# A hybrid decoder layer on eight cores: transposes moved from the DMA queue to TensorE, and a reordered start and end

### What is the reference?

```python
h = rms_norm(x, norm_w)                       # x: (8, 2048, 1024) float32
a_q, a_k, a_v, a_gate, b_q, b_k, b_v, b_gate, b_low, m_a, m_b = split(h @ w_in)
# mixer a: rotary, sliding window of 128 with sinks, 16 heads of 64, 2 kv heads
q, k = rope(a_q, positions), rope(a_k, positions)   # [x1 cos - x2 sin, x2 cos + x1 sin]
o_a = sliding_window_attention(q, k, a_v, sinks) * silu(a_gate)
y_a = o_a @ w_a_proj
# mixer b: gated linear attention, 4 heads, keys 128, values 256
log_a = log_sigmoid(b_low @ gate_up + gate_bias) / 16
b = cumsum(log_a)                             # within a chunk
q_e, k_e = b_q * 128**-0.5 * exp(b), b_k * exp(-b)
o_b = causal(q_e @ k_e.T) @ v + q_e @ state   # state: decayed sum of k_s^T v
o_b = rms_norm(o_b, b_out_norm_w) * silu(b_gate)
y_b = o_b @ w_b_proj
x = x + (sigmoid(m_a) * y_a + sigmoid(m_b) * y_b) @ w_out
return rms_norm(x, final_norm_w)
```

### What was edited?

DMA transposes are gone: KE and OB of every group are transposed by TensorE into PSUM, ScalarE copies KE's to KTOK, VectorE reads OB's from PSUM. The first q weights are laid out and loaded in halves of 256 columns, with a wait for each half. The norm weights and the first positions are loaded as one row each, on ScalarE's queue, and spread over the partitions by matmuls with ones. The rotary partner of the second q unit is made by matmuls in a PSUM tile of its own turn (SW). The second half of the angle tables is computed in five places instead of two. The last block is squared whole; the block before it is multiplied by the norm weights on VectorE and scaled on ScalarE.

```diff
-    o = [("Q", 0), ("KV", 0), ("Q", 1)]
+    o = [("Q", 0), ("KV", 0), ("Q", 1), ("SW", 1)]
...
+            def features_q(u, w, src):
+
+                claim(u)
+                p = bank(u)
+                for c in range(4):
+                    if u[1] < 2 and c % 2 == 0:
+                        e.wait_ge(sw[("q", u[1])] if c == 0 else s["dqh%d" % u[1]], 16)
+                    for k in range(8):
+                        m = e.matmul(p[:, c * 256:(c + 1) * 256], lhsT=w[:, c // 2, k, (c % 2) * 128:(c % 2) * 128 + 128],
+                                     rhs=src[:, k, :], start=(k == 0), stop=(k == 7))
+                m.then_inc(s["p_Q"], 1)
...
+            def swap_second():
+
+                u = ("SW", 1)
+                e.wait_ge(s["v_rqB"], 2)
+                claim(u)
+                for j in range(2):
+                    m = e.matmul(bank(u)[:, 512 * j:512 * j + 512], lhsT=swap_f, rhs=RQB[:, 2 * j:2 * j + 2, :], start=True, stop=True)
+                m.then_inc(s["p_swap"], 1)
+
+            e.wait_ge(s["dnw"], 16)
+            for j in range(2):
+                m = e.matmul(bigs[0][:, 512 * j:512 * j + 512], lhsT=ones_f[0:1, :], rhs=nw_row[:, 512 * j:512 * j + 512],
+                             start=True, stop=True)
+            m.then_inc(s["p_nw"], 1)
+            e.wait_ge(s["v_tab"], 1)
+            e.matmul(pk4[:], lhsT=ones_f[0:1, :], rhs=pos_row, start=True, stop=True).then_inc(s["p_pos"], 1)
...
-                if g == 0:
-                    kT(g)
+                kT(g)
...
-                if g == 0 or not nxt:
-                    obT(n0)
+                obT(n0)
...
-                if g == 0 or not nxt:
-                    obT(n1)
+                obT(n1)
...
-                if g == 0 or g == NG - 1:
-                    e.wait_ge(s["p_ob"], (0 if g == 0 else 2) + b + 1)
-                else:
-                    e.wait_ge(s["dob%d" % b], 16 * g)
+                e.wait_ge(s["p_ob"], n + 1)
...
-            c_fin(2 * m)
             c_fin_last()
...
+                e.activation(out=JK[:], in_=xt(n), func=AF.Square, accum_out=small[:, 33:34]).then_inc(s["a_csq"], 1)
+
+            def c_fin_before():
+
+                e.wait_ge(s["g_rc"], NBLK - 1)
+                e.wait_ge(s["v_xw"], 1)
+                e.activation(out=XW, in_=XW, func=AF.Copy, scale=small[:, 36:37]).then_inc(s["a_fin"], 1)
...
+            def wload_q(u, half):
+                dst = WS[0][:, u].rearrange("p k c -> p (k c)")[:, 2048 * half:2048 * half + 2048]
...
             x_load(0)
-            e.dma_start(out=normw, in_=norm_w).then_inc(s["dnw"], 16)
             x_load(1)
             e.dma_start(out=cst_sb[:], in_=cst).then_inc(s["dconst"], 16)
-            e.dma_start(out=pos_in[0].bitcast(I32), in_=pos[0]).then_inc(s["dpos0"], 16)
             x_load(2)
             x_load(3)
-            swap_q(1)
             e.dma_start(out=pos_in[1].bitcast(I32), in_=pos[1]).then_inc(s["dpos1"], 16)
             x_load(4)
             x_load(5)
```

More of the change, by code:

```diff
@@ L29 @@
 SEM_NAMES = (
-    "dx0 dx1 dx2 dconst dpos0 dpos1 dnw dgup dlate dlow dkv dtab dcs0 dcs1 dsw dswk dkT dob0 dob1 dhs0 dhs1 dhs2 dhs3 dh0 dh1 dh2 dh3 "
+    "dx0 dx1 dx2 dconst dpos0 dpos1 dnw dgup dlate dlow dkv dqh0 dqh1 dtab dcs0 dcs1 dsw dswk dhs0 dhs1 dhs2 dhs3 dh0 dh1 dh2 dh3 "
     "dys0 dys1 dyl0 dyl1 dxb0 dxb1 dxb2 dxb3 dst0 dst1 "
-    "p_hT p_swap p_Q p_KV p_GA p_MA p_YA p_sc p_pv p_oT p_LOW p_GK p_QE p_KE p_V p_GB p_MB p_YB p_OUT "
+    "p_hT p_nw p_pos p_swap p_Q p_KV p_GA p_MA p_YA p_sc p_pv p_oT p_LOW p_GK p_QE p_KE p_V p_GB p_MB p_YB p_OUT "
     "p_att p_kT p_o p_inc p_ob "
-    "v_set v_tab v_var v_h v_rqB v_rqA v_rkB v_kv v_msk v_den v_rec v_on v_sga v_oT v_ya "
-    "v_spl v_low v_gup v_scan v_qe v_ke v_atm v_vo v_ob v_sgb v_inc v_obT v_yb v_mrg v_cadd v_vc v_fin "
-    "a_tab a_sinkexp a_sq a_hT a_exp a_tga a_tma a_gk a_ln a_dec a_eb a_enb a_V a_kT a_sqo a_tgb a_tmb a_csq "
+    "v_set v_nw v_tab v_var v_h v_rqB v_rqA v_rkB v_kv v_msk v_den v_rec v_on v_sga v_oT v_ya "
+    "v_spl v_low v_gup v_scan v_qe v_ke v_atm v_vo v_ob v_sgb v_inc v_obT v_yb v_mrg v_cadd v_xw v_vc v_fin "
+    "a_tab a_sinkexp a_sq a_hT a_exp a_tga a_tma a_fin a_gk a_ln a_dec a_eb a_enb a_V a_kT a_sqo a_tgb a_tmb a_csq "
     "g_set g_sel g_rs g_T g_K g_rso g_S g_mrg g_rc"
@@ L90 @@
 FIRST_EXPLICIT = PLACE[("LOW", 0)]
-FREED_BY = {"Q": "v_rqA", "KV": "v_kv", "GA": "v_sga", "MA": "a_tma", "YA": "v_ya", "LOW": "v_low",
+FREED_BY = {"Q": "v_rqA", "SW": "g_T", "KV": "v_kv", "GA": "v_sga", "MA": "a_tma", "YA": "v_ya", "LOW": "v_low",
             "QE": "v_qe", "KE": "v_ke", "V": "a_V", "GB": "v_sgb", "MB": "a_tmb", "YB": "v_yb", "OUT": "v_cadd"}
@@ L160, in build @@
         neghalf = sb("neghalf", [128, 4], F32)
-        OBT = [sb("obt%d" % i, [128, 8, 128], BF16) for i in range(2)]
         epsb = sb("epsb", [128, 1], F32)
@@ L181, in build @@
         OS = [RO[:, 1536 + 512 * i:2048 + 512 * i].rearrange("p (b c) -> p b c", b=2) for i in range(2)]
+        WQ = WS[0][:].rearrange("p u k c -> p u (k c)").rearrange("p u (h k c) -> p u h k c", h=2, k=8)
         r1b = R1[:].bitcast(BF16)
@@ L186, in build @@
         KE = r1b[:, 2, 0:1024].rearrange("p (h t) -> p h t", h=4)
-        KTOK = r1b[:, 2, 1024:2048].rearrange("p (h b d) -> p h b d", h=4, b=2)
+        KTOK = r1b[:, 2, 1024:2048].rearrange("p (b h d) -> p b h d", b=2, h=4)
         C = R2[:, 0:2, :].rearrange("p a (h n) -> p (a h) n", h=2)
@@ L192, in build @@
         F1 = CS[:].rearrange("p a b t -> p (a b) t")
+        XW = CS[:].rearrange("p a b t -> p (a b t)")
         ATT = RO[:, 0:512].rearrange("p (h i) -> p h i", h=4)
@@ L210, in build @@
         swap_f = F0[:, 512:640]
+        nw_row, pos_row = R1[0:1, 1, :], R1[0:1, 2, 0:512]
         setup = WS[4][:].rearrange("p u k c -> p (u k c)").bitcast(F32)
@@ L288, in Q @@
                 g, u = q // 2, q % 2
-                if g == 0:
-                    weights("q", u)
                 if q in (0, 2):
                     e.wait_ge(s["a_hT"], q + 2)
-                features(("Q", q), WS[0][:, u], hr(g), "p_Q")
+                if q == 0:
+                    e.wait_ge(s["v_nw"], 1)
+                features_q(("Q", q), WQ[:, u], hr(g))
             def KV(g):
@@ L479, in inc @@
                 if pair == 0:
-                    if n < 2:
-                        e.wait_ge(s["a_kT"], 1)
-                    else:
-                        e.wait_ge(s["dkT"], 16 * (n // 2))
+                    e.wait_ge(s["a_kT"], n // 2 + 1)
                 else:
@@ L487, in inc @@
                     h = 2 * pair + hh
-                    m = e.matmul(pk4[:, hh * 256:(hh + 1) * 256], lhsT=KTOK[:, h, n % 2, :],
+                    m = e.matmul(pk4[:, hh * 256:(hh + 1) * 256], lhsT=KTOK[:, n % 2, h, :],
                                  rhs=VB[n % 3][:, h * 256:(h + 1) * 256], start=True, stop=True)
@@ L530, in tensor_program @@
                             GA(2 * g)
+                        else:
+                            swap_second()
                     elif sl == 1:
@@ L655, in h @@
                 c = j % 4
-                e.scalar_tensor_tensor(out=HB[j % 2], in0=X3[j % 3], scalar=small[:, 8 + c:9 + c], in1=normw,
+                w = bigs[0][:] if j < 2 else normw
+                e.scalar_tensor_tensor(out=HB[j % 2], in0=X3[j % 3], scalar=small[:, 8 + c:9 + c], in1=w,
                                        op0=ALU.mult, op1=ALU.mult).then_inc(s["v_h"], 1)
@@ L663, in angles_a, with turns @@
                 tab = s["v_tab"]
-                e.wait_ge(s["dpos%d" % half], 16)
                 if half == 0:
                     e.wait_ge(s["dconst"], 16)
-                e.tensor_copy(out=ang, in_=pos_in[half].bitcast(I32)).then_inc(tab, 1)
-                e.wait_ge(tab, base + 1)
-                e.tensor_scalar(out=ang, in0=ang, scalar1=invf_sb, scalar2=None, op0=ALU.mult).then_inc(tab, 1)
+                    e.wait_ge(s["p_pos"], 1)
+                    src = pk4[:]
+                else:
+                    e.wait_ge(s["dpos1"], 16)
+                    e.tensor_copy(out=ang, in_=pos_in[1].bitcast(I32)).then_inc(tab, 1)
+                    e.wait_ge(tab, base + 1)
+                    src = ang
+                e.tensor_scalar(out=ang, in0=src, scalar1=invf_sb, scalar2=None, op0=ALU.mult).then_inc(tab, 1)
                 e.wait_ge(tab, base + 2)
                 e.tensor_scalar(out=uu, in0=ang, scalar1=1.0 / (2.0 * math.pi), scalar2=None, op0=ALU.mult).then_inc(tab, 1)
+            def turns(half):
+                base = 11 * half
+                uu, ki = tt[1], tt[2]
+                tab = s["v_tab"]
                 e.wait_ge(tab, base + 3)
@@ L682, in angles_b @@
                 C2 = TWO_PI - C1
-                PI_LO = 3.1415925
-                ang, uu, ki, rr, rc = tt[0:5]
+                ang, uu, rr = tt[0], tt[1], tt[3]
                 tab = s["v_tab"]
@@ L691, in angles_b, with cosine @@
```

(111 more changed lines are left out.)

### Where does the old version spend its time?

The page is one execution under the profiler, slowest core; times in us unless marked ns, Lnnn a source line. Parts: engine busy times, 40 slices in busy tenths (PEclk is TensorE's granted clock), DMA queues, the critical chain, the costliest instruction groups (busy, mean ns, idle before and its releaser), DMA issues.

```text
span 720.5 us, 16147 instructions; the slowest of 8 cores (719.0 to 722.3 us)
## 1 busy us (share of the span) xinstructions
PE 674.4 (94%) x6157; PEld 540.1 (75%) x6174; DVE 438.7 (61%) x685; ACT 268.8 (37%) x414; POOL 195.3 (27%) x196
## 2 busy tenths in 40 slices
PE   1768999999999999999999999999999999999995
PEld 0546788888888888877988858778587685886872
DVE  5548776767678675664554484564756556555655
ACT  3214644344443443235422452223623225233131
POOL 4123122130403121130150522604216034151321
PEclk9998999999999999999999999999999999999999
DMA  8999714239523232389998213404242032321332
GB/s 202 167 233 192 186 53 132 95 99 214 137 86 110 66 103 86 91 188 167 194 184 150 45 45 118 103 33 108 83 117 74 31 103 59 109 69 45 117 103 88
DMA packets 52873, 82.58 MB, mean 115 GB/s; under 512 B 24411, under 2 KB 26971, under 8 KB 52798
## 3 DMA queue, kind: packets, MB, share of 16 engines
q1 hardware_dynamic: 41822, 59.87, 28.8%
q0 software_dynamic: 10976, 21.69, 19.5%
HBM read 71.91 MB, written 17.56 MB: 124 GB/s over the span
## 4 chain that ended last, share of the span: by engine, by line
PE 85%; DMA 6%; DVE 4%; issue 2%; ACT 1%; SPq 1%; POOL 0%; DVEq 0%; POOLq 0%; ACTq 0%
PE bigA L266 28%; PE bigB L266 28%; PE bigA L276 7%; PE bigB L276 7%; DMA x<-x 2%; PE ps L317 2%; DMA ws<-w_units 2%; PE pk L329 2%; PE tp L340 1%; DMA r<-r 1%; PE ps L471 1%; PE pk L488 1%; PE ps L473 1%; PE tp L284 1%; PE bigB L301 1%
## 5 line engine op out<-in xcount | busy, mean ns | idle before, releaser
L266 PE MATMUL bigA<-hR,ws 128*128 128x256 bf16 x1536 | 176.9, 274 | 5.9 <-DMA ws<-w_units 5.9
L266 PE MATMUL bigB<-hR,ws 128*128 128x256 bf16 x1536 | 177.3, 274 | 0.0
L266 PEld LDWEIGHTS bigA<-hR,ws 128*128 128x128 bf16 x1536 | 149.3, 98 | 26.0 <-issue 7.4
L266 PEld LDWEIGHTS bigB<-hR,ws 128*128 128x128 bf16 x1536 | 149.3, 98 | 19.8 <-issue 1.5
L1133 ACT ACTIVATE ra<-ps 128x1024 bf16<-128x1024 f32 x60 | 61.3, 1022 | 75.9 <-PE ps L317 75.9
L1367 POOL TENSOR_TENSOR ra<-r 128x256 bf16<-128x256 f32 x60 | 46.9, 811 | 148.4 <-DMA r<-r 148.4
L266 PE MATMUL bigA<-GR,ws 128*128 128x256 bf16 x544 | 62.2, 273 | 0.7 <-DVE lows L790 0.7
L266 PEld LDWEIGHTS bigA<-GR,ws 128*128 128x128 bf16 x544 | 52.7, 98 | 7.6 <-issue 1.1
L266 PE MATMUL bigB<-GR,ws 128*128 128x256 bf16 x480 | 54.8, 273 | 0.3 <-DVE GR L767 0.3
L266 PEld LDWEIGHTS bigB<-GR,ws 128*128 128x128 bf16 x480 | 46.6, 98 | 6.1 <-issue 0.6
L740 DVE TENSOR_TENSOR ra<-ra,maskF 128x1024 bf16<-128x1024 bf16 x60 | 44.2, 736 | 11.3 <-ACT ra L1133 11.3
(11 more groups left out here) (185 smaller groups left out, 967.4 us busy)
## 6 DMA issues: line engine op xcount, KB each, us to landing
ws<-w_units POOLq DMA_DIRECT2D x18, 1024.0 KB, 20.6
x<-x SPq DMA_DIRECT2D x25, 512.0 KB, 5.0
r<-r SPq DMA_DIRECT2D x60, 128.0 KB, 2.3
out<-x SPq DMA_DIRECT2D x14, 512.0 KB, 2.9
yscr<-ys SPq DMA_DIRECT2D x16, 256.0 KB, 2.7
hscr<-hR SPq DMA_DIRECT2D x8, 512.0 KB, 5.3
hR<-hscr SPq DMA_DIRECT2D x8, 512.0 KB, 3.9
ys<-yscr SPq DMA_DIRECT2D x16, 256.0 KB, 2.8
```

Source lines behind the costliest of these rows:

```text
L266: m = e.matmul(p[:, c * 256:(c + 1) * 256], lhsT=w[:, k, c * 128:(c + 1) * 128], rhs=src[:, k, :], start=(k == 0), stop=(k == 7))
```

### What were the times without the change?

| what | value |
|---|---|
| time, median of 3 | 724.78 us |
| time of the profiled execution | 725.83 us |
| span on the page; all cores | 720.5 us; 719.0 to 722.3 us |
| granted TensorE clock, mean of each core | 0.987 to 0.992 |
| busy share PE / DVE / ACT / POOL | 94% / 61% / 37% / 27% |
| L266 matmuls, 128x256 (dense units) | 274 ns each in the page's mean |
| L877, VectorE read of a transposed OB from SBUF | 1382 ns each, 24 of them |
| L1405, GpSimd power 128x1 | 610 ns each |
| DMA share, 0 to 22, 22 to 35, 35 to 57, 57 to 75 us | 0.91, 1.08, 1.05, 1.10 |
| granted clock in the same four stretches | 1.00, 1.00, 0.84, 0.91 |

### Faster or slower?

Run time stayed within half a per cent, down by 0.29%.

The changed kernel takes 722.92 us (median), the kernel before 725.33 us in the runs beside it; the ratio is 0.9971 (95% interval 0.9959 to 0.9982), which is 2.1 us of 724.78. The direction was forecast, the time lies in the range, but the gain is 2.1 us where 5 were forecast. (Single executions in which one die ran at a lower clock are left out of the ratio; the medians hold them.)

A forecast was written before the change was run, and what follows sets the result against it. The prediction took TensorE to bound the kernel, with no gap to fill in the second half. It summed 8.5 - 12 - 1.5 = -5 us, from 724.8 to 719.8 us, with a range of 714.5 to 726.5.

The forecast's parts named there:

- transposes in the second pass: Second half, TensorE without gaps: seven KE and twelve OB sets at 0.45 us each add 8.5 us to the path.
- the start: Start, where TensorE waits: earlier first q matmul, fifth x block without a wait, less the second partner's matmuls; about -12 us.
- the tail: End of kernel: one whole square instead of two halves, no sum, a power no longer slowed; about -1.5 us.
- The first q unit: Start: with half a unit wanted first and wide loads gone, first q matmul near 15 us instead of 21.8, about 6.5.
- the opposite case: Start: saturated DMA engines hand over weights no sooner, start gives back only 5 us, time 727 us; chance of slower 0.15.
- The stall behind the fifth x block: First pass: x block issued some 25 us earlier removes 4.11 us of TensorE idling and some 3 us of half clock.
- the new matmuls: Start: making the second q unit's partner on TensorE costs 1.79 us.
- the two parts of the start: Start: earlier first q matmul, 6.5 us; fifth x block's wait and low clock removed, less the partner's matmuls, 5.3 us.
- The power that should have gone back to 0.55 us: Tail: a power no longer slowed to 1.51 us beside a VectorE pass, part of the tail's 1.5 us.

### Why the prediction had the direction right and the size wrong

The forecast was 5 us faster: 8.5 us added by transposes in the second pass, 12 us gained in the start, 1.5 us gained in the tail. Measured on core 5, the slowest in both profiled executions, the start gave 9.5 (by the first att matmul of the second pass), the second pass took 8.8 and the tail gave 0.3 us: 1.1 us in the span (722.3 to 721.2). So the terms that failed are the start, 2.5 us short, and the tail, 1.2 short. The main cause of so small an outcome is that two large terms of the same size cancel, and the transposes are the one that stays to the end: with them alone put back on the DMA queue the kernel takes 716.3 us, ratio 0.9853, against 0.9971 with them on TensorE.

- **The transposes, forecast at 19 x 0.45 = 8.5 us: right.** The lead falls from 9.54 us at the first att matmul of the second pass to 0.78 us at the last, and without the transposes on TensorE the same stretch lasts 328.27 us instead of 336.75. TensorE was full there and nobody on it had waited for the DMA transposes, so taking them off the DMA queue bought nothing. The Trainium skill, page "VectorE: DVE Perf Modes", section "The three transpose paths", gives 390 ns for a 128x128 bf16 transpose on TensorE and 1309 ns by DMA, and its rules advise TensorE where PSUM will do. By that rule the change should help; here eight in a row hold TensorE 0.45 us, less than the page's price for two, and are still the dearer way, since TensorE sets the time and the DMA queue did not.

- **The first q unit "near 15 us: about 6.5 us": right for that matmul, wrong as a gain.** It began at 15.60 instead of 21.82 us. But the next unit needs the k and v weights, which stand behind all of the first q weights in GpSimd's queue, whatever the halves: in the kernel before they landed at 24.6 us and the unit began at 27.89, so that with weights no sooner than then it could gain 3.2 us at most (an estimate from these two times). Now they landed at 26.19 us, TensorE waited 1.9 us for the second q half and 3.4 us for them, and the unit then ran at a lowered clock (its first 8 matmuls 1.84 us, before 1.04). The first scores of core 5 began at 34.00 us, before at 33.92: gain zero. The step that failed is that a start of one matmul was carried as a gain to the end without asking what the next one waits for. The prediction had named the opposite case, weights that come no sooner than before, only as a risk; for the k and v weights it came true on six of the eight cores (landed at 23.1 to 24.6 us before, at 22.0 to 26.2 after). On the two cores where they came sooner the gain was real: core 2 began the unit at 22.16 and its scores at 28.18 us, before at 32.16. The time is that of the slowest core, and five of eight gained 0.1 us or nothing up to the first scores.

- **What kept those weights back.** The wide loads that the change removes (768 KB of norm weights and positions) were replaced ahead of the weights by 768 KB of second positions and a fifth x block, which now go out at 11 to 13 us instead of 42. With these held until the k and v weights had landed, the first k and v unit began at 22.1 to 23.4 us and the first scores at 28.1 to 29.4 on all cores. That the two queues share the engines agrees with the Trainium skill, "DMA: Bandwidth & Descriptors", section "Queues, rings and completion order", by which each DMA engine goes round the queues that have work.

- **But holding these two back did not pay.** In that same run the fourth q unit's exchange then took 15.58 us to land, scores waited 2.7 to 6.0 us for it, the clock fell (0.92 granted from 75 to 90 us on the slowest core), and the time was 726.85 us, ratio 1.0008: worse than the changed kernel. An early arrival alone does not explain it. Cores 2 and 7 of the changed kernel reached score group 9 as soon (69.2 and 69.4 us; 69.9 on the slowest core of that run) and waited at most 0.4 us for the same exchange; until 75 us their DMA engines moved 202 GB/s in the mean, those of that slowest core 182. The DMA share is near 1 up to 75 us in the kernels before and after (1.10 and 1.09 from 57 to 75 us), so the start looks bound by the sum of its transfers. That is argued, not shown: a kernel with fewer bytes in the start was not tried.

- **The stall behind the fifth x block, forecast at 4.1 us of waiting and some 3 of low clock, less 1.8 for the new matmuls: too small.** From score group 2 to 20 core 5 gained 9.2 us. Waits for masked scores in this stretch fell from 6.8 to 3.2 us, and three units no longer run at the low clock: in the kernel before they took 5.99, 3.72 and 5.33 us, at full clock 3.66, 2.11 and 3.66, together 5.6 us. The two make up the 9.2. The new matmuls (1.95 us) cost nothing: they stand ahead of score group 2, where a wait for masked scores fell from 3.26 to 0.55 us, and score group 0 to 2 took 8.37 us instead of 8.57. With the exchange alone put back, score groups 2 to 4 take 17.0 us on the slowest core instead of 8.4, and the kernel is 3.0 us slower (ratio 1.0012), less than the stall, because the weights then come sooner. So the two parts of the start were missed in opposite directions, 6.5 forecast for 0 and 5.3 for 9.2, and that their sum came near the forecast is luck.

- **The tail, forecast at 1.5 us: the last vector pass did come 1.45 us sooner after the last matmuls, the end only 0.3.** The last three stores, 1 MB, are now issued between 716.96 and 718.54 us and take the DMA engines until 720.4 us at about 390 GB/s. With the first of them sent some 4.6 us sooner the tail takes 9.25 to 9.50 us on the eight cores instead of 10.45 to 10.70. The step that failed took the end of the compute for the end of the kernel. The power that should have gone back to 0.55 us was slowed again, 1.44 us for the first of the two, by a new vector pass beside it.

- **Not explained: about 0.9 us.** The time of an execution exceeds its slowest span by 1.74 to 3.99 us (median 2.73, 19 executions beside the four variants) in the kernel before, by 1.80 to 1.87 in the nine executions of the changed one, and by at most 1.98 in the four variants, with DMA transposes or without. This part of the gain lies outside what the trace records; which part of the change brings it was not tried.

### What carries over to other kernels?

Before moving work onto the engine that sets the time, price it at that engine's rate: what is slow elsewhere but waited for by nobody is free, and 0.45 us on the bound engine is 0.45 us. When a start is bound by transfers, follow the arrivals of all that the next few steps need, in order; an earlier first matmul is worth nothing if the second one's data come at the same time, and a transfer that is held back is waited for later. At the end look at the bytes still to be stored, not at the last instruction.

### What was unexpected in the hardware?

- A short wait of TensorE in the start can be paid twice: of the six cores that waited 2.3 to 3.6 us for the k and v weights, four then took 1.34 to 1.87 us for the first 8 matmuls of that unit (core 5: 1.84 us, granted clock 0.87 from 22 to 35 us) and two 1.03 us, as did cores 2 and 7, which had waited 1.0 and 1.9 us.
- The eight cores of one execution differ by 4.8 us (716.4 to 721.2) though all do the same: the k and v weights reach them between 22 and 26 us, and the difference stays to the end.
- GpSimd's power on 128x1 takes 0.54 to 0.57 us in all its other calls and about 1.4 to 1.5 us while VectorE multiplies two float32 tiles from SBUF beside it, in both kernels.
